# The first products of a hybrid decoder layer over half the positions, on four row tiles that are loaded first

## The chip, the cores and the metric

The kernel runs on the 8 cores of one Trainium2 chip. Each core executes the same program on its own data: it owns one block of 128 of the 1024 positions, and computes the layer's output for that block alone. The metric is the device time of one execution in microseconds (us), which is that of the slowest of the 8 cores. Nothing is exchanged between cores.

## The reference, cut to what matters

A decoder layer of width 1024 over 1024 positions, in float32. What the change touches is its head: the normed and modulated input `h`, and the first projection that reads it (512 columns of `w_in`, named lx here, which feed the recurrent mixer).

```python
def rms_norm(x, g):
    y = xf * lax.rsqrt(jnp.mean(xf * xf, axis=-1, keepdims=True) + EPS)
    return (y * g.astype(jnp.float32)).astype(x.dtype)
...
# h = RMSNorm(x) * (1 + scale_mix(c)) + shift_mix(c)      scale_mix, shift_mix = c @ w_mod (two of its six column blocks)
# u = h @ W_in                                            one projection, its columns split among three mixers
# A: convolution module   B: sparse attention   C: recurrent block (conv of width 4, gates, scan over all positions)
# merged = sum_b sigmoid(h @ W_merge + b)_b * y_b ;  x += gate_mix(c) * (merged @ W_out)
# x += gate_ffn(c) * SwiGLU(RMSNorm(x) * (1 + scale_ffn(c)) + shift_ffn(c)) ; final RMSNorm
```

The scan needs `h` of all earlier positions, so each core computes the head for up to 1024 positions, although it owns 128.

## The kernel before, in words

Everything is written by hand in five instruction streams, one for each engine (TensorE, ScalarE, VectorE, GpSimd and SyncE, which issues the loads); semaphores order them. The order of the code within a stream is the order of execution.

**Row tiles.** The input lies in 8 row tiles `X[:, i, :]` of 128 positions x 1024 channels. For each tile ScalarE squares and sums it (`square(i)`, L619) and takes the root (`root(i)`, L623); VectorE takes the reciprocal and scales the tile by it (`scale_x(i)`, L1370 and L1371); TensorE transposes it in 8 pieces into two PSUM banks (`turn_x(i)`, L921); and VectorE (even tiles and 7) or ScalarE (1, 3, 5, 6) copies it to `XT` (`turned_x(i)`, L1375 or L627), which holds 8 channel tiles k of 128 channels x 1024 positions. There are four pairs of banks, so tile i + 4 waits for the copy of tile i.

**Modulation.** Channel tile k needs its 128 scales and shifts. VectorE makes them from two tiles of `w_mod` (`WM`, loads 2k and 2k + 1) by one dot product each (`mod0_dot`, L1380), and `mod0_finish(k)` (L1395) raises `gsc_ready`. ScalarE then writes scale * XT + shift twice (`modulate`, L632): rounded to a short float format (`HH`) and in full (`HPL`). VectorE subtracts the two (`h_low`, L1401): `HL` is the low part. The weights of lx come in four units of two k tiles each; ScalarE makes their high half `HIU` (`hi`, L374), VectorE their low half `LOU` (`low`, L380).

**Products.** For each k, each half of the positions (`positions(0)` and `positions(1)`, 512 each) and each c of four column tiles, TensorE runs three products into PSUM bank c + 4 * half: high x high, low weight x high, high x low input (`lx_products`, L928). So k = 0 takes 12 products for each half, and k = 1 follows on its own `HL`. Banks 4 to 7 belong to the second half, banks 0 to 3 to the first, and the transposes use all eight before.

**Loads.** SyncE issues the 8 tiles of x (at most four at a time: tile i + 4 waits until tile i has landed), then the unit lx0, four tiles of `WM`, lx1, and so on. `WM` has 7 places.

After lx the same units of 512 KB stream through a ring for the other projections (kc, vc, ks, vs and so on, L966), then the recurrent block's gates, attention, the merge and the feed-forward part.

Of the kernel before, what the change touches and what calls it, by code (L numbers as in the profile page):

```python
# [25 lines left out]
P = 128  # L26
# [104 lines left out]
def build(nc):  # L131
# [17 lines left out]
    with ctx:  # L149
# [126 lines left out]
        def sm(a, n):  # L276
# [22 lines left out]
            att_mx att_ex key_pos key_ready tw_clear tw_ready tw_mm b_ready q2_plain q2_hi q2_lo mask_made  # L299
            pc_ready rexp_ready keys_mm keys_ex att_v rb_mm att_oo small_mm small_used g_diag fill_used gm_ready ln_sq  # L300
            ln_rec ln_rstd ln_norm ln_tanh ln_silu y_full att_hi att_lo merged_step mp_used g1_mm g1_ready g2_mm g2_ready
            mt_mm m_out x1_ready x1_sq x1_rstd x1_bias xn_ready x2t_mm h2_plain h2_hi h2_lo
            f_silu f_prod ft_mm f_hi f_lo fin_ready fin_sq fin_rstd fin_bias fin_row fin_act part_mm""".split()
        s = {n: sem(n) for n in names}
        raw_loaded = [sem(f"raw_loaded{i}") for i in range(NRL + NRLX)]

# [87 lines left out]


        HALF = NB // 2
        TURNED_BY_ACT, TURNED_BY_DVE = (1, 3, 5, 6), (0, 2, 4, 7)

        def positions(half):
            return slice(half * HW, (half + 1) * HW)  # L400

        def x_banks(i):

            b = 2 * ((i + 3) % 4)
            return flat[:, HW * b:HW * (b + 2)].rearrange("p (k n) -> p k n", k=KT)


# [47 lines left out]
        def _(sp):  # L455
# [15 lines left out]
            def load_unit(name):  # L471
                slot_free(sp, name, RAW_BEFORE)
                src = modr_d[int(name[3]), int(name[4])] if name.startswith("mod") else units_d[PE_USED[AT[name]] - 1]
                sp.dma_start(raw(name), src).then_inc(unit_landed(AT[name])[0], 16)
# [21 lines left out]
                sp.dma_start(GM[:, n, :], bmerge_d[n].partition_broadcast(P)).then_inc(s["bm_loaded"], 16)  # L496

            sp.dma_start(CROW[0:1, :], c_d.unsqueeze(0)).then_inc(s["c_loaded"], 16)
            for i in range(NB):
                load_x(i)  # L500
            load_unit("lx0")
            for k in range(KT):
                if k and k % 2 == 0:
                    load_unit(f"lx{k // 2}")
                load_mod0(2 * k)
                load_mod0(2 * k + 1)
# [104 lines left out]
        def _(act):  # L611
# [24 lines left out]
            act.wait_ge(s["cols_loaded"], 16)  # L636
            act.activation(SQ2[:, 0:1], col("valid"), ACT.Sqrt)
            act.wait_ge(s["const_step"], 1)
            for i in range(NB):
                square(i)  # L640
                root(i)
                if i >= 3 and i % 2:
                    turned_x(i - 2)
            turned_x(6)
            hi("lx0")
            act.wait_ge(s["x_sq"], NB)
            act.wait_ge(s["gsc_ready"], 1)
            act.wait_ge(s["xt_out_dve"], 2)
            act.wait_ge(s["xt_out_act"], 2)
            modulate(0, positions(0), 1)  # L650
            act.wait_ge(s["xt_out_dve"], len(TURNED_BY_DVE))
            act.wait_ge(s["xt_out_act"], len(TURNED_BY_ACT))
            modulate(0, positions(1), 1)
# [210 lines left out]

            square_parts([SQ2[:, m:m + 1] for m in range(3)], "x1_ready", "x1_sq")
            act.wait_ge(s["x1_sq"], 3)
            act.wait_ge(s["x1_bias"], 1)
            act.activation(RSTD[:, 0:1], SQ2[:, 2:3], ACT.Sqrt, bias=RTMP[:, 0:1]).then_inc(s["x1_rstd"], 1)

            for n in QK:  # L870
# [29 lines left out]
            act.activation(RTMP[:, 5:6], col("valid"), ACT.Sqrt)  # L900
            square_parts(SQF, "fin_ready", "fin_sq")
            act.wait_ge(s["fin_sq"], 3)
            act.wait_ge(s["fin_bias"], 1)
            act.activation(RTMP[:, 2:3], SQF[2], ACT.Sqrt, bias=RTMP[:, 1:2]).then_inc(s["fin_rstd"], 1)
            act.wait_ge(s["fin_rstd"], 2)
            act.activation(OUTR[:, 0:HW], XF[:, 0:HW], ACT.Identity, scale=RSTD[:, 1:2]).then_inc(s["fin_act"], 1)
# [3 lines left out]
        def _(pe):  # L910
            pe.wait_ge(s["ident_made"], 1)
            def turn_x(i):

                if i >= HALF:
                    on_act = i - HALF in TURNED_BY_ACT
                    pe.wait_ge(s["xt_out_act" if on_act else "xt_out_dve"], (TURNED_BY_ACT if on_act else TURNED_BY_DVE).index(i - HALF) + 1)
                if i == 3:
                    pe.wait_ge(s["c_out"], 1)
                pe.wait_ge(s["x_scaled"], i + 1)
                for k in range(KT):  # L920
                    last = pe.transpose(x_banks(i)[:, k, :], X[:, i, k * P:(k + 1) * P], IDENT[:])  # L921
                last.then_inc(s["xt_mm"], 1)
# [11 lines left out]
            for h in range(2):  # L934
                last = pe.matmul(PS[:, 4 + h, :], ONES[0:1, :], CROW[0:1, h * HW:(h + 1) * HW], start=True, stop=True)
            last.then_inc(s["c_mm"], 1)
            for i in range(NB):
                turn_x(i)

            pe.wait_ge(s["xt_out_act"], len(TURNED_BY_ACT))  # L940
            for k in range(KT - 1):
                wait_unit(pe, f"lx{k // 2}")
                for half in range(2):
                    if k == 0 and half:
                        pe.wait_ge(s["xt_out_dve"], len(TURNED_BY_DVE))
                    pe.wait_ge(s["h_lo"], half + 1 if k == 0 else 2 * k + 2)
                    for c in range(CC):
                        last = lx_products(c, k, half)
                if k % 2 == 1:
                    last.then_inc(s["w_mm"], 1)  # L950

# [402 lines left out]
        def _(dve):  # L1354
# [45 lines left out]
                dve.wait_ge(s["h_plain"], n)  # L1400
                dve.tensor_tensor(HL[:, k, ps], HPL[:, k, ps], HH[:, k, ps].bitcast(F32), ALU.subtract).then_inc(s["h_lo"], inc)  # L1401

            for i in range(NB):
                if i == 0:
                    dve.wait_ge(s["c_mm"], 1)
                    dve.tensor_copy(CROW[:], PS[:, 4:6, :].rearrange("p b n -> p (b n)")).then_inc(s["c_out"], 1)
                scale_x(i)
                if i >= 2 and i % 2 == 0:
                    turned_x(i - 2)
            mod0_dot(0)  # L1410
            mod0_dot(1)
            mod0_finish(0)
            low("lx0")
            h_low(0, positions(0), 1, 1)
            turned_x(NB - 1)
            mod0_dot(2)
            h_low(0, positions(1), 2, 1)
            mod0_dot(3)
            mod0_finish(1)
            for k in range(1, KT):  # L1420
                if k < KT - 1:
# [361 lines left out]
            for m, (a, e) in enumerate(PARTS):  # L1783
                dve.wait_ge(*((s["part_mm"], 1) if m == 1 else unit_used(f"wo{a // HW}3")))
                link(dve.tensor_tensor(X1[:, a:e], PS[:, WO_BANK[m], 0:e - a], G1B[:, a:e], ALU.mult))
                dve.tensor_tensor(X1[:, a:e], X1[:, a:e], XO[:, a:e], ALU.add).then_inc(s["x1_ready"], 1)
            bias_of([SQ2[:, m:m + 1] for m in range(2)], RTMP[:, 0:1], "x1_sq", "x1_bias")
            dve.wait_ge(s["x1_rstd"], 1)
            link(dve.reciprocal(RSTD[:, 0:1], RSTD[:, 0:1]))
            dve.tensor_scalar(SPREAD[:], IDENT[:], RSTD[:, 0:1], None, ALU.mult).then_inc(s["xn_ready"], 1)  # L1790
# [46 lines left out]
            for m, (a, e) in enumerate(PARTS):  # L1837
# [3 lines left out]
                dve.wait_ge(s["fin_ready"], m + 1)  # L1841
                if m == 0:
                    link(dve.tensor_tensor(XF[:, a:e], X1[:, a:e], FNB[:, a:e], ALU.mult))
            bias_of(SQF, RTMP[:, 1:2], "fin_sq", "fin_bias")
            link(dve.tensor_tensor(XF[:, HW:], X1[:, HW:], FNB[:, HW:], ALU.mult))
            dve.wait_ge(s["fin_rstd"], 1)
            dve.reciprocal(RSTD[:, 1:2], RTMP[:, 2:3]).then_inc(s["fin_rstd"], 1)
# [108 lines left out]
```

## Time and profile before

| | us |
|---|---|
| runs of the kernel before | 448.33 and 463.64, median 455.99 |
| the profiled execution, its own time | 451.31 |
| its span on the slowest core (core 5), first to last instruction | 449.6 |
| spans of the other cores | 440.9 to 447.3 |
| TensorE busy on core 5 | 410.9 (91% of the span) |
| VectorE, ScalarE busy | 344.2 (77%), 232.8 (52%) |

The profiled execution's time stands 1.7 us above its slowest core's span. All rows below are of core 5 unless they say otherwise; times in them are us from the first instruction of the core.

### The profile page before, as it was taken

The page shows a single profiled execution, that of the slowest core. Times are in us where ns is not written, and L with a number is a line of the kernel's source. Part 1 is how long each engine was busy: PE and PEld are TensorE (multiplying, and loading weights), DVE is VectorE, ACT ScalarE, POOL GpSimd, SP SyncE. Part 2 cuts the span into 40 slices and gives each one's busy share as a digit, 9 for nine tenths or more (in the row PEclk, how much of TensorE's full clock was granted, in tenths as well). Part 3 has the DMA queues.
Part 4 walks back from the last instruction along what each step waited for, and adds up shares of the span by engine and source line. Part 5 has one row for each costly group of instructions (what it writes and reads, how often), then busy time and mean ns, then how long its engine had stood idle before and what let it go on. Part 6 is the DMA issues. An engine that isn't in the chain of part 4 may idle for free.

```text
span 449.6 us, 5253 instructions; the slowest of 8 cores (440.9 to 449.6 us)
## 1 busy us (share of the span) xinstructions
PE 410.9 (91%) x1811; PEld 282.7 (63%) x1811; DVE 344.2 (77%) x613; ACT 232.8 (52%) x329; POOL 16.0 (4%) x65
## 2 busy tenths in 40 slices
PE   4759999999969998998999999799998999999973
PEld 1647888778738976654544344344466878888862
DVE  5788868799399766999879985526364999998854
ACT  3945557103443468375773333240154988868652
POOL 7400000000000100000000000000000000000000
PEclk9979999999969999999999999979999999999987
DMA  7999971114465399999967889759997899999911
GB/s 198 310 337 331 305 233 56 49 41 147 152 202 164 95 304 339 283 294 336 320 216 203 247 239 270 207 145 301 338 342 261 261 336 330 340 326 319 321 75 47
DMA packets 34429, 108.12 MB, mean 241 GB/s; under 512 B 7521, under 2 KB 8417, under 8 KB 34402
## 3 DMA queue, kind: packets, MB, share of 16 engines
q1 hardware_dynamic: 30242, 106.76, 75.0%
q10 hardware_dynamic: 4160, 1.03, 1.2%
q8 instruction: 14, 0.23, 0.2%
q14 instruction: 13, 0.11, 0.1%
HBM read 106.22 MB, written 0.52 MB: 237 GB/s over the span
## 4 chain that ended last, share of the span: by engine, by line
PE 67%; DMA 12%; DVE 11%; ACT 6%; issue 3%; SPq 1%; DVEq 0%; ACTq 0%
PE PS L1093 16%; PE PS L966 10%; PE PS L928 9%; PE PS L1076 8%; DMA RAWU<-units 6%; PE PS L1339 5%; PE PS L1293 3%; PE PS L1025 3%; PE PS L989 3%; PE PS L1179 3%; PE PS L1163 2%; DVE LOU L380 2%; DMA X<-x 2%; DMA WM<-mod 2%; DMA MP<-mod_rest 2%
## 5 line engine op out<-in xcount | busy, mean ns | idle before, releaser
L1093 PE MATMUL PS<-RAWU,OWNW 128*128 128x512 f32 x128 | 60.7, 608 | 0.7 <-DVE GM L1709 0.6
L1093 PEld LDWEIGHTS PS<-RAWU,OWNW 128*128 128x128 f32 x128 | 22.5, 189 | 26.0 <-issue 23.3
L380 DVE TENSOR_TENSOR LOU<-RAWU,HIU 128x1024 fp32r<-128x1024 f32 x25 | 29.8, 1220 | 11.0 <-ACT HIU L374 10.9
L828 ACT ACTIVATE PTR<-PS,SM 128x512 f32<-128x512 f32 x26 | 16.3, 684 | 34.1 <-PE PS L1163 27.2
L1380 DVE CUSTOM_DVE_ANT_0 MP<-MP,CROW,COLS 128x1024 f32<-128x1024 f32 x20 | 24.9, 1280 | 9.4 <-DMA MP<-mod_rest 9.4
L1527 DVE SCALAR_TENSOR_TENSOR CACC<-CVI,COLS,CACC 128x128 f32<-128x128 f32 x120 | 32.1, 342 | 0.0
L928 PE MATMUL PS<-HH,HIU 128*128 128x512 f32 x64 | 26.3, 411 | 4.5 <-DVE HL L1401 4.5
L374 ACT ACTIVATE HIU<-RAWU 128x1024 fp32r<-128x1024 f32 x25 | 25.6, 1053 | 4.2 <-DMA RAWU<-units 4.2
L928 PE MATMUL PS<-HH,LOU 128*128 128x512 f32 x64 | 26.1, 407 | 0.0
L928 PE MATMUL PS<-HL,HIU 128*128 128x512 f32 x64 | 25.9, 404 | 0.0
L380 DVE TENSOR_TENSOR LOU<-RAWU,HIX 128x1024 fp32r<-128x1024 f32 x19 | 22.7, 1220 | 1.0 <-ACT HIX L374 1.0
L989 PE MATMUL PS<-XR,WAX 128*128 128x512 f32 x32 | 17.0, 658 | 6.4 <-ACT RA L692 6.4
L966 PE MATMUL PS<-HH,HIU 128*128 128x512 f32 (+1 forms) x96 | 22.7, 378 | 0.0
L374 ACT ACTIVATE HIX<-RAWU 128x1024 fp32r<-128x1024 f32 x19 | 19.6, 1055 | 3.0 <-DMA RAWU<-units 3.0
L966 PE MATMUL PS<-HH,LOU 128*128 128x512 f32 (+1 forms) x96 | 21.2, 363 | 0.0
L966 PE MATMUL PS<-HL,HIU 128*128 128x512 f32 (+1 forms) x96 | 21.1, 362 | 0.0
L632 ACT ACTIVATE HH<-XT,SM 128x1024 fp32r<-128x1024 f32 (+1 forms) x9 | 10.3, 1149 | 20.4 <-DVE SM L1395 16.5
L1380 DVE CUSTOM_DVE_ANT_0 WM<-WM,CROW,COLS 128x1024 f32<-128x1024 f32 x16 | 20.4, 1279 | 0.3 <-DMA WM<-mod 0.3
L1076 PE MATMUL PS<-HIX,H2H 128*128 128x512 f32 x50 | 19.5, 391 | 0.0
L1076 PE MATMUL PS<-HIX,H2L 128*128 128x512 f32 x50 | 19.5, 389 | 0.0
L966 PEld LDWEIGHTS PS<-HH,HIU 128*128 128x128 f32 x96 | 16.8, 188 | 3.9 <-issue 1.2
L966 PEld LDWEIGHTS PS<-HH,LOU 128*128 128x128 f32 x96 | 16.9, 188 | 2.6
(317 smaller groups left out, 933.9 us busy)
## 6 DMA issues: line engine op xcount, KB each, us to landing
RAWU<-units SPq DMA_DIRECT2D x108, 512.0 KB, 9.3
MP<-mod_rest SPq DMA_DIRECT2D x20, 512.0 KB, 9.5
WM<-mod SPq DMA_DIRECT2D x16, 512.0 KB, 8.0
RAWY<-units SPq DMA_DIRECT2D x16, 512.0 KB, 9.6
RAWX<-units SPq DMA_DIRECT2D x16, 512.0 KB, 10.6
RAWU<-mod_rest SPq DMA_DIRECT2D x12, 512.0 KB, 8.3
X<-x SPq DMA_DIRECT2D x8, 512.0 KB, 6.7
GM<-b_merge SPq DMA_DIRECT2D x3, 512.0 KB, 7.5
```

The lines of the kernel that those rows point to most:

```text
L374: act.activation(high_half(name), raw(name), ACT.Copy).then_inc(s["w_hi"], 1)
L380: dve.tensor_tensor(low_half(name), raw(name), high_half(name).bitcast(F32), ALU.subtract).then_inc(s["w_lo"], 1)
L828: last = act.activation(PTR[:, t % 3, g, :], ps, ACT.Exp, bias=NEGB[:, block:block + 1])
L928: ins = pe.matmul(PS[:, c + 4 * half, :], w[:, k % 2, c * P:(c + 1) * P], h[:, k, positions(half)], start=(k == 0 and n == 0), stop=(k == ...
L966: last = pe.matmul(out, w[:, k, :], h[:, k, a:a + n], start=(i == 0), stop=(i == 3 * KT - 1))
L989: last = pe.matmul(PS[:, 6 + half, :], WAX[:, c % 2, a, :], XR[:, c % 2, half * HW:(half + 1) * HW], start=True, stop=True)
L1025: last = pe.matmul(flat[:, a:a + NCV], w[:, k, :], OWNW[:, k, :], start=(k == 0), stop=(k == KT - 1))
L1076: last = pe.matmul(out, h[:, k, :], w[:, i, cols], start=(n == 0), stop=(n == len(terms) - 1))
L1093: last = pe.matmul(out, h[:, k, first:first + P], w[:, i, :], start=(k == 0), stop=(k == nk - 1))
L1339: last = pe.matmul(PS[:, 6 + h, :], y[:, i % 2, f, :], w[:, 0, h * HW:(h + 1) * HW], start=(i == 0 and f == 0 and n == 0), stop=(i == NF - ...
L1380: return dve.tensor_tensor_reduce(w, w, CROW[:], 1.0, bias, ALU.mult, ALU.add, out)
L1527: ins = dve.scalar_tensor_tensor(CACC[:, c, :], src, w, CACC[:, c, :], ALU.mult, ALU.add)
```

## The change

The first weight unit's k = 0 is multiplied with the first half of the positions as soon as row tiles 0 to 3 are through, and tiles 4 to 7 follow behind these products.

- SyncE loads tiles 0 to 3, then `WM` 0 and 1 and lx0, each when one of the earlier tiles has landed, and only then tiles 4 to 7, each when one of these has landed.
- ScalarE does tiles 0 to 3 (squares, roots, the copies of tiles 1 and 3), then `HH` of k = 0 for the first half, the high half of lx0, and `HPL`; only then the squares and roots of tiles 4 to 7, with the copy of tile 5 between the root of 6 and the square of 7. It copies tile 7 instead of tile 6.
- VectorE does the dots of k = 0 between tile 3 and tile 4, then the low halves; then it scales tiles 4 to 7, with the dots of k = 1 and the copies of tiles 4 and 6 among them.
- TensorE turns tiles 0 to 3, then multiplies by terms: the four column tiles high x high, then low x high, then high x low, each term with its own wait; then it turns tiles 4 to 7, in two pairs of banks (4 to 7) instead of four; then the second half of k = 0.
- Two semaphores for biases at the end of the program become one, `bias_made`, which counts to 2.

```diff
-            for i in range(NB):
+            for i in range(HALF):
                 load_x(i)
+            for n in range(2):
+                sp.wait_ge(x_loaded[n], 16)
+                load_mod0(n)
+            sp.wait_ge(x_loaded[2], 16)
             load_unit("lx0")
-            for k in range(KT):
-                if k and k % 2 == 0:
+            sp.wait_ge(x_loaded[3], 16)
+            load_x(4)
+            sp.wait_ge(wm_loaded[0], 16)
+            load_x(5)
+            sp.wait_ge(wm_loaded[1], 16)
+            load_x(6)
+            sp.wait_ge(unit_landed(AT["lx0"])[0], 16)
+            load_x(7)
+            for k in range(1, KT):
+                if k % 2 == 0:
                     load_unit(f"lx{k // 2}")
...
-            for i in range(NB):
+            for i in range(HALF):
                 square(i)
                 root(i)
-                if i >= 3 and i % 2:
-                    turned_x(i - 2)
-            turned_x(6)
-            hi("lx0")
-            act.wait_ge(s["x_sq"], NB)
-            act.wait_ge(s["gsc_ready"], 1)
+                if i == 2:
+                    turned_x(1)
+            turned_x(3)
             act.wait_ge(s["xt_out_dve"], 2)
             act.wait_ge(s["xt_out_act"], 2)
-            modulate(0, positions(0), 1)
+            act.wait_ge(s["gsc_ready"], 1)
+            act.activation(HH[:, 0, positions(0)], XT[:, 0, positions(0)], ACT.Identity, bias=GSH0[:, 0:1], scale=GSC0[:, 0:1]).then_inc(s["h_hi"], 1)
+            hi("lx0")
+            act.activation(HPL[:, 0, positions(0)], XT[:, 0, positions(0)], ACT.Identity, bias=GSH0[:, 0:1], scale=GSC0[:, 0:1]).then_inc(s["h_plain"], 1)
+            for i in range(HALF, NB):
+                square(i)
+                root(i)
+                if i == 6:
+                    turned_x(5)
+            turned_x(7)
             act.wait_ge(s["xt_out_dve"], len(TURNED_BY_DVE))
             act.wait_ge(s["xt_out_act"], len(TURNED_BY_ACT))
             modulate(0, positions(1), 1)
...
+            for n, (w, h) in enumerate(((wh, HH), (wl, HH), (wh, HL))):
+                if n == 0:
+                    pe.wait_ge(s["w_hi"], SPLIT.index(AT["lx0"]) + 1)
+                    pe.wait_ge(s["h_hi"], 1)
+                elif n == 1:
+                    wait_unit(pe, "lx0")
+                else:
+                    pe.wait_ge(s["h_lo"], 1)
+                for c in range(CC):
+                    pe.matmul(PS[:, c, :], w[:, 0, c * P:(c + 1) * P], h[:, 0, positions(0)], start=(n == 0), stop=False)
+            for i in range(HALF, NB):
+                turn_x(i)
...
+            scale_x(0)
+            scale_x(1)
+            scale_x(2)
+            turned_x(0)
+            scale_x(3)
             mod0_dot(0)
+            turned_x(2)
             mod0_dot(1)
             mod0_finish(0)
             low("lx0")
             h_low(0, positions(0), 1, 1)
-            turned_x(NB - 1)
+            scale_x(4)
+            scale_x(5)
+            scale_x(6)
+            turned_x(4)
+            scale_x(7)
             mod0_dot(2)
-            h_low(0, positions(1), 2, 1)
+            turned_x(6)
             mod0_dot(3)
             mod0_finish(1)
+            h_low(0, positions(1), 2, 1)
```

ScalarE's stream before, from the root of tile 2 on (JUNK is the square's discarded output, SM the small statistics, `[waits ...]` the semaphores that an instruction waits on):

```order
L623 ACTIVATE SM<-SM 128x1 [waits x_sq]
L619 ACTIVATE JUNK,SM<-X 128x1024 [waits x_sq,x_loaded3]
L623 ACTIVATE SM<-SM 128x1 [waits x_sq]
L627 ACTIVATE XT<-PS 128x8x128 [waits xt_mm]
L619 ACTIVATE JUNK,SM<-X 128x1024 [waits x_sq,x_loaded0]
```

and now, from the copy of tile 1 on (the changed kernel has line numbers of its own):

```order
L640 ACTIVATE XT<-PS 128x8x128 [waits xt_mm]
L632 ACTIVATE JUNK,SM<-X 128x1024 [waits x_sq,x_loaded3]
L636 ACTIVATE SM<-SM 128x1 [waits x_sq]
L640 ACTIVATE XT<-PS 128x8x128 [waits xt_mm]
L661 ACTIVATE HH<-XT,SM 128x512 [waits gsc_ready,xt_out_act,xt_out_dve]
L374 ACTIVATE HIU<-RAWU 128x1024 [waits raw_loaded0]
L663 ACTIVATE HPL<-XT,SM 128x512
L632 ACTIVATE JUNK,SM<-X 128x1024 [waits x_sq,x_loaded0]
...
L636 ACTIVATE SM<-SM 128x1 [waits x_sq]
L640 ACTIVATE XT<-PS 128x8x128 [waits xt_mm]
L632 ACTIVATE JUNK,SM<-X 128x1024 [waits x_sq,x_loaded3]
```

The copy of tile 1 now stands ahead of the square of tile 3, the squares of tiles 4 to 7 stand behind `HPL`, and the copy of tile 5 ahead of the square of tile 7.

TensorE's stream now, from the last piece of tile 3 to the second half of k = 0 (before, all 64 transposes stood ahead of all products):

```order
L940 MATMUL PS<-IDENT,X 128x128 x7
L969 MATMUL PS<-HH,HIU 128x512 [waits h_hi,w_hi]
L969 MATMUL PS<-HH,HIU 128x512 x3
L969 MATMUL PS<-HH,LOU 128x512 [waits w_lo]
L969 MATMUL PS<-HH,LOU 128x512 x3
L969 MATMUL PS<-HL,HIU 128x512 [waits h_lo]
L969 MATMUL PS<-HL,HIU 128x512 x3
L940 MATMUL PS<-IDENT,X 128x128 [waits x_scaled,xt_out_dve]
L940 MATMUL PS<-IDENT,X 128x128 x7
L940 MATMUL PS<-IDENT,X 128x128 [waits x_scaled,xt_out_act]
```

The transposes of tiles 4 to 7 stand behind the 12 products, and those of 6 and 7 wait for the copies of 4 and 5.

## Rows read from the trace of the kernel before

**Rows 1.** The chain that ended last, in order of time: start, us, what.

```profile
37.73 38.33 PE PS L928 x168
76.06 10.88 PE PS L966 x48
...
113.58 6.93 DMA RAWU<-units
```

**Rows 2.** VectorE's timeline: start, us, engine, line, operation, shapes, idle before.

```profile
17.09 0.77 DVE L1371 TENSOR_SCALAR X<-X,SM 128x1024 f32<-128x1024 f32 x1
...
23.75 1.29 DVE L1380 CUSTOM_DVE_ANT_0 WM<-WM,CROW,COLS 128x1024 f32<-128x1024 f32 x1 [0.28 <-DMA WM<-mod]
...
24.99 1.28 DVE L1380 CUSTOM_DVE_ANT_0 WM<-WM,CROW,COLS 128x1024 f32<-128x1024 f32 x1
...
26.32 0.16 DVE L1395 TENSOR_TENSOR SM<-SM,COLS 128x1 f32<-128x1 f32 x1
...
28.79 1.22 DVE L1375 COPY XT<-PS 128x1024 f32<-128x1024 f32 x1
29.93 1.27 DVE L1380 CUSTOM_DVE_ANT_0 WM<-WM,CROW,COLS 128x1024 f32<-128x1024 f32 x1
...
31.67 0.69 DVE L1401 TENSOR_TENSOR HL<-HPL,HH 128x512 fp32r<-128x512 f32 x1 [0.46 <-ACT HPL L632]
...
33.59 0.16 DVE L1395 TENSOR_TENSOR SM<-SM,COLS 128x1 f32<-128x1 f32 x1
...
36.36 1.23 DVE L1401 TENSOR_TENSOR HL<-HPL,HH 128x1024 fp32r<-128x1024 f32 x1 [1.40 <-ACT HPL L632]
```

**Rows 3.** ScalarE's timeline.

```profile
13.11 1.06 ACT L619 ACTIVATE JUNK<-X 128x1024 f32<-128x1024 f32 x1
...
15.40 1.05 ACT L619 ACTIVATE JUNK<-X 128x1024 f32<-128x1024 f32 x1
...
16.57 0.29 ACT L623 ACTIVATE SM<-SM 128x1 f32<-128x1 f32 x1
16.77 1.04 ACT L619 ACTIVATE JUNK<-X 128x1024 f32<-128x1024 f32 x1
...
18.13 1.00 ACT L627 ACTIVATE XT<-PS 128x1024 f32<-128x1024 f32 x1
19.04 1.05 ACT L619 ACTIVATE JUNK<-X 128x1024 f32<-128x1024 f32 x1
...
23.65 1.05 ACT L374 ACTIVATE HIU<-RAWU 128x1024 fp32r<-128x1024 f32 x1
26.56 0.81 ACT L632 ACTIVATE HH<-XT,SM 128x512 fp32r<-128x512 f32 x1 [1.86 <-issue]
27.28 0.80 ACT L632 ACTIVATE HPL<-XT,SM 128x512 f32<-128x512 f32 x1
```

**Rows 4.** TensorE: the transposes between 12 and 14 us (line's answer: ns min/median/max, first and last start), then timeline.

```profile
L921 PE MATMUL PS<-IDENT,X x9: 421/421/421, 11.8 to 13.5; 128*128 128x128 f32 x9
...
23.62 1.06 PE L921 MATMUL PS<-IDENT,X 128*128 128x128 f32 x8 [0.93 <-DVE X L1371]
...
29.59 0.63 PE L928 MATMUL PS<-HH,LOU 128*128 128x512 f32 x1
30.01 0.63 PE L928 MATMUL PS<-HL,HIU 128*128 128x512 f32 x1
```

**Rows 5.** Stretches of core 5: TensorE busy (records), granted clock, DMA share, GB/s.

```profile
28.00:29.00 1.00, 0.00 (x0) 0.64 0.99 352
...
34.00:35.00 1.00, 1.00 (x4) 0.50 1.03 340
35.00:36.00 1.00, 1.00 (x5) 0.95 0.94 348
```

**Rows 6.** The load queue's timeline on SyncE: each of these loads waited until an earlier one had landed (X 4 for X 0, `WM` 6 for `WM` 2).

```profile
7.58 0.33 SPq L462 DMA_DIRECT2D X<-x  x1
...
26.98 0.33 SPq L469 DMA_DIRECT2D WM<-mod  x1
```

More of the change, by code:

```diff
@@ L301, in build @@
             ln_rec ln_rstd ln_norm ln_tanh ln_silu y_full att_hi att_lo merged_step mp_used g1_mm g1_ready g2_mm g2_ready
-            mt_mm m_out x1_ready x1_sq x1_rstd x1_bias xn_ready x2t_mm h2_plain h2_hi h2_lo
-            f_silu f_prod ft_mm f_hi f_lo fin_ready fin_sq fin_rstd fin_bias fin_row fin_act part_mm""".split()
+            mt_mm m_out x1_ready x1_sq x1_rstd xn_ready x2t_mm h2_plain h2_hi h2_lo
+            f_silu f_prod ft_mm f_hi f_lo fin_ready fin_sq fin_rstd bias_made fin_row fin_act part_mm""".split()
         s = {n: sem(n) for n in names}
@@ L396, in build @@
         HALF = NB // 2
-        TURNED_BY_ACT, TURNED_BY_DVE = (1, 3, 5, 6), (0, 2, 4, 7)
+        TURNED_BY_ACT, TURNED_BY_DVE = (1, 3, 5, 7), (0, 2, 4, 6)
+        BANK_BEFORE = {4: ("xt_out_dve", 1), 5: ("xt_out_act", 2), 6: ("xt_out_dve", 3), 7: ("xt_out_act", 3)}
         def positions(half):
@@ L402, in x_banks @@
         def x_banks(i):
-            b = 2 * ((i + 3) % 4)
+            b = 2 * ((i + 3) % 4) if i < HALF else 6 - 2 * (i % 2)
             return flat[:, HW * b:HW * (b + 2)].rearrange("p (k n) -> p k n", k=KT)
@@ L866, in _ @@
             act.wait_ge(s["x1_sq"], 3)
-            act.wait_ge(s["x1_bias"], 1)
+            act.wait_ge(s["bias_made"], 1)
             act.activation(RSTD[:, 0:1], SQ2[:, 2:3], ACT.Sqrt, bias=RTMP[:, 0:1]).then_inc(s["x1_rstd"], 1)
@@ L902, in _ @@
             act.wait_ge(s["fin_sq"], 3)
-            act.wait_ge(s["fin_bias"], 1)
+            act.wait_ge(s["bias_made"], 2)
             act.activation(RTMP[:, 2:3], SQF[2], ACT.Sqrt, bias=RTMP[:, 1:2]).then_inc(s["fin_rstd"], 1)
@@ L914, in turn_x @@
                 if i >= HALF:
-                    on_act = i - HALF in TURNED_BY_ACT
-                    pe.wait_ge(s["xt_out_act" if on_act else "xt_out_dve"], (TURNED_BY_ACT if on_act else TURNED_BY_DVE).index(i - HALF) + 1)
+                    evicted, n = BANK_BEFORE[i]
+                    pe.wait_ge(s[evicted], n)
                 if i == 3:
@@ L936, in _, with lx_step @@
             last.then_inc(s["c_mm"], 1)
-            for i in range(NB):
+            for i in range(HALF):
                 turn_x(i)
-            pe.wait_ge(s["xt_out_act"], len(TURNED_BY_ACT))
-            for k in range(KT - 1):
-                wait_unit(pe, f"lx{k // 2}")
-                for half in range(2):
[L944 to L948, printed above, removed]
+            wh, wl = halves("lx0", 2)
+            for n, (w, h) in enumerate(((wh, HH), (wl, HH), (wh, HL))):
[10 more added lines that the diff above has]
+                turn_x(i)
+            def lx_step(k, half, done):
+                wait_unit(pe, f"lx{k // 2}")
+                pe.wait_ge(s["h_lo"], done)
+                for c in range(CC):
+                    ins = lx_products(c, k, half)
+                return ins
+            lx_step(0, 1, 2)
+            for k in range(1, KT - 1):
+                for half in range(2):
+                    last = lx_step(k, half, 2 * k + 2)
                 if k % 2 == 1:
@@ L1401, in h_low @@
                 dve.tensor_tensor(HL[:, k, ps], HPL[:, k, ps], HH[:, k, ps].bitcast(F32), ALU.subtract).then_inc(s["h_lo"], inc)
[L1403 to L1409, printed above, removed]
+            dve.wait_ge(s["c_mm"], 1)
+            dve.tensor_copy(CROW[:], PS[:, 4:6, :].rearrange("p b n -> p (b n)")).then_inc(s["c_out"], 1)
+            scale_x(0)
[3 more added lines that the diff above has]
+            scale_x(3)
             mod0_dot(0)
+            turned_x(2)
             mod0_dot(1)
@@ L1786, in _ @@
                 dve.tensor_tensor(X1[:, a:e], X1[:, a:e], XO[:, a:e], ALU.add).then_inc(s["x1_ready"], 1)
-            bias_of([SQ2[:, m:m + 1] for m in range(2)], RTMP[:, 0:1], "x1_sq", "x1_bias")
+            bias_of([SQ2[:, m:m + 1] for m in range(2)], RTMP[:, 0:1], "x1_sq", "bias_made")
             dve.wait_ge(s["x1_rstd"], 1)
@@ L1843, in _ @@
                     link(dve.tensor_tensor(XF[:, a:e], X1[:, a:e], FNB[:, a:e], ALU.mult))
-            bias_of(SQF, RTMP[:, 1:2], "fin_sq", "fin_bias")
+            bias_of(SQF, RTMP[:, 1:2], "fin_sq", "bias_made")
             link(dve.tensor_tensor(XF[:, HW:], X1[:, HW:], FNB[:, HW:], ALU.mult))
```

## The prediction

> **What bounds the kernel now.** I read the spans and the granted clock of all cores first, then the chain that ended last, then the timelines of VectorE, ScalarE, TensorE and the load queue for the first 40 us. In the chain the reader is to see that the weight products start their unbroken run at 37.73 (168 products in 38.33 us, 0.228 us each), that the next projections follow on without a gap, and that TensorE's next wait is for a load which is itself issued only when TensorE's progress has freed a place [rows 1]. So whatever moves that start at 37.73 moves the end, and work that TensorE does before it counts only if it delays it.
>
> What sets 37.73 is a ladder of small steps. `HL` of k = 1 starts at 36.36 and is ready at 37.59 [rows 2]. It waits for ScalarE's modulation of k = 1, which waits for the scale of k = 1, made at 33.59 behind the dots of k = 1, and these stand behind the copy of tile 7 and the low halves of k = 0 [rows 2]. TensorE's 24 products of k = 0 are done by about the same time: they run at 0.427 us each at first (starts at 29.59 and 30.01, granted clock 0.50, which is 1.2 GHz) and the clock is back at 2.4 GHz only in the slice from 35 [rows 4, 5]. Starting half of them earlier thus gains nothing by itself. The ladder has to get shorter.
>
> **The change, part by part, as starts on core 5.** Loads first. Before, the first item (X 0) landed at 7.58 and the twelfth (`WM` 2) at 26.98, 1.76 us for each 512 KB [rows 6]. The change permutes the same items and always keeps three or more in flight, so I estimate `WM` 0, `WM` 1, lx0 at 14.9, 16.6 and 18.4, X 4 to X 7 at 20.2, 21.9, 23.7 and 25.3, and `WM` 2 as before. Each comes before its use below, so the loads cost nothing; the gain from an early `WM` 0 (its dot stood at 23.75, waiting for the load, [rows 2]) is real and goes into the next step.
>
> *Up to the first products.* The copy of tile 1 now stands ahead of the square of tile 3 on ScalarE. The transposes of tile 1 end at 13.5 + 0.42 = 13.92 [rows 4], so ScalarE waits, and the copy takes 0.91 from start to next start (18.13 to 19.04, [rows 3]): the square of tile 3 goes from 13.11 to 14.88. From a square's start to the root's end is 16.57 + 0.29 - 15.40 = 1.46, and from there to the scaled tile 17.86 - 16.86 = 1.00 [rows 2, 3]: tile 3 is scaled at 17.34. VectorE then: dot 0 (1.24 to the next start), copy of tile 2 (1.14), dot 1, and 1.33 after its start the scale [rows 2]: 17.3 + 1.24 + 1.14 + 1.33 = 21.0, where it was 26.32. ScalarE: `HH` at 21.25, the high half of lx0 at 21.97 and ready at 23.02, `HPL` at 22.9, ready at 23.7 [rows 3]. The first product starts at 23.1 instead of about 29.0. The low halves (24.2, 24.8) come before their terms. TensorE has then been idle since tile 3 ended at about 18.4. Before, an idle stretch of that kind (behind tile 7, from 23.62 + 1.06 = 24.68) took the clock down in the slice from 28 to 29 [rows 4, 5]; so I take 12 products at 0.427 = 5.1, to 28.2.
>
> *The cost.* The squares of tiles 4 to 7 used to be finished by 22. Now that of tile 4 starts behind `HPL`, at 23.6, and those of 5 and 6 follow at the pace of 15.40 to 16.77, 1.37 each [rows 3]; tile 6 is scaled at 28.8. The transposes of tile 4 stand behind the 12 products: 28.2 to 29.3; those of tile 5 end at 30.2. ScalarE then copies tile 5 before it may square tile 7, which starts at 30.2 + 0.91 = 31.1; the root is there at 32.6, tile 7 is scaled at 33.6. Behind it stand, in VectorE's stream, dot 2, the copy of tile 6, dot 3 and the scale of k = 1: 33.5 + 1.24 + 1.14 + 1.33 = 37.2, where it was 33.59. That is +3.6 on the ladder. From there nothing is changed (ScalarE is free of the second half's two modulations at 37.45): `HL` of k = 1 starts 2.77 behind, at 40.0, and k = 1 could start 1.37 behind that, at 41.35, instead of 37.73.
>
> *The clock once more.* The second half of k = 0 needs `HL` of that half: copy of tile 6 done at 36.0, `HH`, `HPL` to 37.5, `HL` to 38.3 (before: 31.67 + 0.69 = 32.36, [rows 2]). TensorE ends tile 7 at 34.7 and is idle to 38.35, much as before its first products of today, where the clock fell [rows 5]. At half speed the 12 products end at 38.35 + 5.1 = 43.5, at full speed by 41.1, ahead of the ladder. So the clock adds 0 to 2.2 to the 3.6, and the sum lies between +3.6 and +5.8. On core 5 before nearly all of the 24 products of k = 0 ran at half speed, from 29.0 to 35 [rows 4, 5], which is nearer to the upper end; a clock that rises within the 12 products takes something off. I take 1.4, so **+5.0**: k = 1 starts near 42.8. On the profiled execution 451.31 + 5.0 = 456.3 us. This execution stands between the two runs (448.33 and 463.64), near their median of 455.99, so I give **456.3**.
>
> *Edits at no cost.* Two pairs of banks instead of four: tile 6 waits for the copy of tile 4 (30.4) and tile 7 for the copy of tile 5 (31.1), and tile 7 is scaled only at 33.6. The order by terms changes starts only by what stands above. The joint bias semaphore counts two events that are 350 us apart.
>
> **A rule weighed.** The slow transposes start every 0.213 (nine of them in 1.7 us) and last 0.421, so a tile of 8 takes 7 x 0.213 + 0.42 = 1.91; that of tile 7 took 1.06 [rows 4]. In between TensorE did nothing but transposes, so the clock rose on them. The Trainium skill (TensorE: Matmul & The Clock Gate, Part 4: PE-mode transpose) says that transpose mode does not bring the full clock, as it does not count as busy in the same way. The trace disagrees for these float32 transposes. By the page tiles 4 to 7 and all products of k = 0 would run slow in the changed kernel, which is the second rival.
>
> **The rivals.** (a) *The clock holds* over the idle 34.7 to 38.35. Then the ladder alone decides: +3.6, 454.9 us. For it: the idle stretch is 3.65 here, and before, with TensorE idle from 24.68, the clock was still partly up in the slice from 28 to 29 [rows 5]. Against it: it did fall, and three idle stretches follow one another now. (b) *The clock never comes back while transposes and short product groups alternate.* Tile 4 then takes 28.2 to 30.1 and tile 5 ends at 31.8 (7 x 0.213 + 0.42 each), the square of tile 7 starts at 32.7, it is scaled at 35.2, turned at 37.1, copied at 38.1; `HL` of the second half is ready at 40.5, 12 slow products end at 45.6: +7.9, 459.2 us. It decides from the point where the second products end behind 41.35. For it: tiles 0 and 1 were turned at that pace. Against it: the later ones were not. (c) *Faster:* the ladder gets shorter, not longer. `WM` 3 lands about 1.5 after `WM` 2, at 28.4; if tile 7 were through by then, the scale of k = 1 stood at 29.7 and k = 1 at 33.8: -3.9, 447.4 us. It decides at 29.0 for the root of tile 7, 3.6 ahead of my 32.6; the order of ScalarE's stream speaks against it, as every step of it is a duration from a row. (d) *The delay is swallowed:* TensorE waits 6.93 for a load from 113.58 [rows 1], and if that load were bound by something else than TensorE's progress, the end would not move, 451.3 us. Against it: it is issued directly behind the end of the projection before it.
>
> **How the numbers follow.** The forecast (+5) 0.55, (a) 0.12, (b) 0.13, (c) 0.08, (d) 0.12. The cases span 447.4 to 459.2, and the same kernel's two runs lie 15 us apart, mostly upward of the profiled one. The range of 448 to 465 leaves out (c) and the tops. A measurement of this kernel tells about 2%, or 9 us, from no change. No case but (b) comes near +9; half of it and a tenth of the forecast's share make 0.12 for slower by over 2%; half of (c), 0.04, for faster; 0.84 for within 2%.
>
> **What would show it.** In the new profile: first product near 23.1 and at half clock; the dot of `WM` 0 near 17.3; the square of tile 7 at 31.1, directly behind the copy of tile 5; the scale of k = 1 near 37.2; granted clock 0.50 again before 38.35; k = 1 near 42.8; a gap of some 3.6 us in TensorE before the second half. I am wrong if the square of tile 7 starts before 29, if the loads of X 4 to X 7 land later than ScalarE reaches them, or if a later wait shrinks by what the start loses.

## The result, and the profile of the changed kernel

| | before | changed |
|---|---|---|
| median of the runs, us | 448.79 (10 runs) | 454.12 (11 runs) |
| profiled execution, slowest core's span, us | 451.31, 449.6 (core 5) | 453.42, 451.7 (core 2) |
| ratio of the times | | 1.0125, 95% interval 1.0101 to 1.0148 |

The kernel became slower by 5.6 us (1.25% of 448.79). The forecast was +5.0. The medians themselves differ by 5.3. That is less than the 2% that had been named as the bound of a clear difference; with this many runs it stands clear of no change. Runs in which the cores of one die (cores 0 to 3 or 4 to 7) ran at a lower granted clock (up to 502.17 us) are left out of this ratio; on the two chips of the experiments nearly every run, those of the kernel before included, was of that kind, so the ratios there compare slow runs with slow ones.

The chain that ended last, in order of time, of the changed kernel's core 2 (start, us, what); it answers to [rows 1]:

```profile
14.84 1.15 ACT JUNK L632 x2
...
22.96 5.43 PE PS L969 x12
28.39 1.76 PE PS L940 x16
...
31.09 1.15 ACT JUNK L632 x2
...
38.37 42.72 PE PS L947 x180
81.09 10.88 PE PS L1002 x48
...
118.14 6.89 DMA RAWU<-units
```

The reader is to see the new chain: 12 products (L969), then the transposes of tiles 4 and 5 (L940) behind them, then the square of tile 7 (L632). The second group of k = 0 starts at 38.37 and 180 products run from there without a gap; the wait for a load that stood at 113.58 stands at 118.14. It moved with the rest and did not shrink. Further on the picture is less clear. Counted from the first square and as means of the eight cores, these two executions are 6.1 us apart at the first product of the next projection and 3.5 at the last instruction. Their spans are 444.3 and 447.7 on the mean, and other executions of the changed kernel have up to 451.7, so whether some of the delay is really taken up behind this load stays open.

ScalarE's timeline of the same core, for [rows 3]:

```profile
13.92 1.02 ACT L640 ACTIVATE XT<-PS 128x1024 f32<-128x1024 f32 x1 [1.21 <-PE PS L940]
14.84 1.05 ACT L632 ACTIVATE JUNK<-X 128x1024 f32<-128x1024 f32 x1
...
23.52 1.04 ACT L632 ACTIVATE JUNK<-X 128x1024 f32<-128x1024 f32 x1
...
30.17 1.02 ACT L640 ACTIVATE XT<-PS 128x1024 f32<-128x1024 f32 x1 [2.46 <-PE PS L940]
31.09 1.05 ACT L632 ACTIVATE JUNK<-X 128x1024 f32<-128x1024 f32 x1
```

ScalarE waits 1.21 for tile 1's transposes before it may square tile 3, starts the square of tile 4 at 23.52, then stands still for 2.46 with tile 7 landed, because the copy of tile 5 is next in its stream.

VectorE, for [rows 2]: the first dot, the scale of k = 0, the scale of k = 1, and `HL` of k = 1.

```profile
17.22 1.27 DVE L1416 CUSTOM_DVE_ANT_0 WM<-WM,CROW,COLS 128x1024 f32<-128x1024 f32 x1
...
20.87 0.16 DVE L1431 TENSOR_TENSOR SM<-SM,COLS 128x1 f32<-128x1 f32 x1
...
32.59 0.16 DVE L1406 RECIPROCAL SM<-SM 128x1 f32<-128x1 f32 x1 [2.07 <-ACT SM L636]
...
37.12 0.16 DVE L1431 TENSOR_TENSOR SM<-SM,COLS 128x1 f32<-128x1 f32 x1
...
39.87 1.23 DVE L1437 TENSOR_TENSOR HL<-HPL,HH 128x1024 fp32r<-128x1024 f32 x1 [0.44 <-ACT HPL L645]
```

The scale of k = 0 comes 5.5 us earlier than in [rows 2], that of k = 1 3.5 us later. The 9 us in between have two parts of about equal size. VectorE waits 5.65 us there (1.03 before), 1.91 of it for the high half of lx0 and 2.07 for the root of tile 7. The rest is work that used to stand ahead of the first scale, above all the scaling of tiles 4 to 7.

TensorE's second group with the first product of k = 1, and the granted clock around it (columns as in [rows 5]):

```profile
38.37 0.77 PE L947 MATMUL PS<-HH,HIU 128*128 128x512 f32 x1 [3.62 <-DVE HL L1437]
...
42.82 0.39 PE L947 MATMUL PS<-HH,HIU 128*128 128x512 f32 x1
```

```profile
28.00:29.00 1.00, 1.00 (x10) 0.91 1.02 336
...
34.00:36.00 2.00, 0.75 (x7) 0.75 0.97 320
36.00:37.00 1.00, 0.00 (x0) 0.50 1.03 299
...
38.00:39.00 1.00, 0.63 (x2) 0.50 0.89 311
...
41.00:42.00 1.00, 1.00 (x4) 0.58 0.93 287
42.00:43.00 1.00, 1.00 (x6) 1.00 1.31 389
```

TensorE idles for 3.62 us behind tile 7, the clock goes from 2.4 to 1.2 GHz in it, and the 12 products of the second half take 4.45 us (38.37 to 42.82) instead of the 2.87 that they take at full speed (experiment e3 below). So k = 1 starts at 42.82, although its input is ready at 41.10.

### The profile page after: what moved, and what is told of

Same layout as the page of the kernel before. It is cut to its first block, busy times and chain, and to the rows that moved or that the text cites. A ratio compares the mean times of both kernels' runs of the same rounds, so it can differ in the third digit from the quotient of the medians.

```text
span 451.7 us, 5262 instructions; the slowest of 8 cores (444.0 to 451.7 us)
## 1 busy us (share of the span) xinstructions
PE 410.1 (91%) x1811; PEld 283.3 (63%) x1811; DVE 345.3 (76%) x613; ACT 233.4 (52%) x329; POOL 15.8 (3%) x65
## 3 DMA queue, kind: packets, MB, share of 16 engines
q10 hardware_dynamic: 4160, 1.03, 1.2%
## 4 chain that ended last, share of the span: by engine, by line
PE 70%; DVE 12%; DMA 8%; ACT 6%; issue 3%; SPq 0%; ACTq 0%; DVEq 0%
PE PS L1129 16%; PE PS L1002 10%; PE PS L947 9%; PE PS L1112 8%; DMA RAWU<-units 5%; PE PS L1375 5%; PE PS L1329 3%; PE PS L1061 3%; PE PS L1025 3%; DVE LOU L380 3%; PE PS L1215 2%; PE PS L1199 2%; DMA MP<-mod_rest 2%; PE PS L1168 1%; DMA X<-x 1%
## 5 line engine op out<-in xcount | busy, mean ns | idle before, releaser
L947 PE MATMUL PS<-HH,HIU 128*128 128x512 f32 x60 | 24.2, 404 | 3.6 <-DVE HL L1437 3.6
L947 PE MATMUL PS<-HH,LOU 128*128 128x512 f32 x60 | 24.0, 401 | 0.0
L947 PE MATMUL PS<-HL,HIU 128*128 128x512 f32 x60 | 23.9, 398 | 0.0
L1002 PEld LDWEIGHTS PS<-HL,HIU 128*128 128x128 f32 x96 | 16.9, 188 | 2.5
```

The lines of the kernel that those rows point to most:

```text
L947: ins = pe.matmul(PS[:, c + 4 * half, :], w[:, k % 2, c * P:(c + 1) * P], h[:, k, positions(half)], start=(k == 0 and n == 0), stop=(k == ...
L1002: last = pe.matmul(out, w[:, k, :], h[:, k, a:a + n], start=(i == 0), stop=(i == 3 * KT - 1))
```

## The experiments

The runs were made on two further chips, on which the kernel before itself takes 467.16 and 474.14 us, so only ratios and differences are compared across chips. I got the intervals of these ratios by resampling the runs of both kernels. The table gives, as means over the eight cores and counted from the start of the first square, when the scale of k = 1 is made, when the first product of k = 1 starts, and when the first product of the next projection (kc) starts, which is the end of TensorE's unbroken lx run.

| kernel | scale of k = 1 | first product of k = 1 | first kc product | ratio to before |
|---|---|---|---|---|
| before | 25.33 | 29.47 | 67.65 | 1 |
| changed | 29.38 | 35.65 | 73.75 | 1.0125 (1.0101 to 1.0148) |
| changed, again (e5) | 28.87 | 35.52 | 74.80 | 1.010 (1.006 to 1.012) |
| square of 7 first (e1) | 27.27 | 33.68 | 72.46 | 1.004 (1.000 to 1.006) |
| products behind tile 7 (e2) | 28.98 | 33.38 | 72.03 | 1.004 (1.000 to 1.009) |
| both (e7) | 26.74 | 31.33 | 71.03 | 1.004 (0.998 to 1.008) |
| idle time filled (e3) | 29.38 | 33.51 | 72.22 | 1.008 (1.004 to 1.013) |
| by columns (e4) | 31.12 | 36.93 | 75.54 | 1.016 (1.011 to 1.019) |
| before, loads only (e8) | 28.35 | 32.48 | 71.50 | 1.004 (1.000 to 1.008) |
| ladder first (e6) | 22.22 | 27.42 | 67.00 | 0.995 (0.990 to 0.999) |

On both of these chips cores 6 and 7, and in e5 to e7 also 4 and 5, ran at a third clock for stretches of 8 us and more (last section), which makes the kc column of e1 to e8 too large. These stretches begin behind the first product of k = 1, so the two columns ahead of kc are free of them. The intervals of the ratios reach 1.4 to 2.4 us to either side, so the ratios do not tell e1, e2, e7 and e8 apart; the columns from the traces do.

**e1: the square of tile 7 ahead of the copy of tile 5.**

```diff
             for i in range(HALF, NB):
                 square(i)
                 root(i)
-                if i == 6:
-                    turned_x(5)
+            turned_x(5)
             turned_x(7)
```

> The changed kernel, with the square and root of tile 7 ahead of the copy of tile 5 on ScalarE; nothing else. My theory (the ladder: the modulation of k = 1 is late because the square of tile 7 stands behind the copy of tile 5, and that behind the 12 products): the root of tile 7 comes near 29.2 instead of 32.55, VectorE then has tile 7 scaled near 31.4, and the scale of k = 1 comes near 35.1 instead of 37.12; everything behind it moves by 2.0 us, the ratio to the kernel before goes from 1.0125 to about 1.008. TensorE's idle stretch before the second half of k = 0 stays at 3.6 us, since both its ends move. The rival (the end is set by the clock at the second half alone, or by the loads of tiles 4 to 7): no change against the changed kernel, 1.0125.

Measured: the scale of k = 1 came 2.1 us earlier, and the first product of k = 1 2.0 earlier. The ratio was 1.004, better than the 1.008 expected, which lies outside its interval. ScalarE on core 2:

```profile
26.95 1.04 ACT L632 ACTIVATE JUNK<-X 128x1024 f32<-128x1024 f32 x1
...
29.39 1.02 ACT L640 ACTIVATE XT<-PS 128x1024 f32<-128x1024 f32 x1 [0.97 <-PE PS L939]
```

The square of tile 7 follows that of tile 6 by 1.37 and the copy waits instead. TensorE's idle stretch before the second group was 3.62, as expected. So the place of one instruction pair in ScalarE's stream is worth about 2 of the 5.6 us, and the rival (clock or loads alone) is out.

**e2: the first group of products behind the transposes of tile 7.**

```diff
-            wh, wl = halves("lx0", 2)
-            for n, (w, h) in enumerate(((wh, HH), (wl, HH), (wh, HL))):
-                ...
-                for c in range(CC):
-                    pe.matmul(PS[:, c, :], w[:, 0, c * P:(c + 1) * P], h[:, 0, positions(0)], start=(n == 0), stop=False)
             for i in range(HALF, NB):
                 turn_x(i)
+            wh, wl = halves("lx0", 2)
+            for n, (w, h) in enumerate(((wh, HH), (wl, HH), (wh, HL))):
+                ...
```

> The changed kernel, with the 12 products of the first half moved behind the transposes of tile 7, directly ahead of the second half; ScalarE, VectorE and SyncE as in the change. My theory (starting the first products early buys nothing, since they are done long before anyone needs them, and they hold up tiles 4 and 5): tile 4 is turned from 26.0, the scale of k = 1 comes 0 to 1.7 us earlier than 37.12, the 24 products of k = 0 run in one go from about 35; k = 1 starts between 41.0 and 43.5 (now 42.82), so the ratio lies between 1.008 and 1.014. The rival (early products are worth their 5.1 us of TensorE time, and the change loses in spite of them): k = 1 starts 4 to 5 us later, ratio about 1.023.

Measured: the scale 0.4 us earlier, the first product of k = 1 2.3 and kc 1.7 earlier, ratio 1.004, below the lower end of what I had expected but on its side; the rival's 1.023 is out by far. Taking back the early start of the first products, which is the point of the change, loses nothing. It gains, since the two groups then follow one another closely and the clock comes back within the first. Core 7:

```profile
35.00:36.00 1.00, 1.00 (x4) 0.50 0.92 332
36.00:38.00 2.00, 2.00 (x9) 0.87 1.03 338
38.00:40.00 2.00, 2.00 (x10) 1.00 0.91 309
```

The scale gains so little because the early products had done one useful thing: they brought the clock up for the transposes. Without them tiles 4 and 5 are turned at half speed, in 3.40 us instead of the 1.91 of the changed kernel. Core 2:

```profile
25.69 3.40 PE L940 MATMUL PS<-IDENT,X 128*128 128x128 f32 x16 [7.60 <-DVE X L1408]
```

and the changed kernel, core 2:

```profile
28.22 1.91 PE L940 MATMUL PS<-IDENT,X 128*128 128x128 f32 x16
```

**e3: TensorE's idle time filled.** Repeats of the first term are added to banks 0 to 3.

```diff
+            def fill(n):
+                for m in range(n):
+                    c = m % CC
+                    pe.matmul(PS[:, c, :], wh[:, 0, c * P:(c + 1) * P], HH[:, 0, positions(0)], start=False, stop=False)
             for i in range(HALF, NB):
                 turn_x(i)
+                if i == 6:
+                    fill(7)
+                if i == 7:
+                    fill(13)
```

> The changed kernel, with 7 more products between tiles 6 and 7 and 13 more between tile 7 and the second half, repeats of the first term added into banks 0 to 3 (so the recurrent mixer's input, and all that follows from it, is not the reference's). They fill TensorE's idle stretches and keep the clock up; nobody waits for them for more than a few tenths. My theory (ladder +3.6, and the second half at half clock on top): the granted clock stays 1.00 past 38.4, the 12 products of the second half take 2.75 instead of 4.45 us, k = 1 starts at the ladder's 41.2 to 41.4 instead of 42.82: 1.4 to 1.6 us gained, ratio about 1.009. The rival (the clock there costs nothing, as the ladder is the later of the two): unchanged, 1.0125.

Measured on core 2:

```profile
33.28 3.24 PE L973 MATMUL PS<-HH,HIU 128*128 128x512 f32 x13
37.15 0.47 PE L947 MATMUL PS<-HH,HIU 128*128 128x512 f32 x1 [0.63 <-DVE HL L1446]
...
40.02 0.47 PE L947 MATMUL PS<-HH,HIU 128*128 128x512 f32 x1
```

```profile
36.00:37.00 1.00, 0.51 (x3) 1.00 0.96 315
37.00:38.00 1.00, 0.85 (x4) 1.00 1.02 274
```

The clock stays at 1.00 and the 12 products take 2.87 us (37.15 to 40.02), on all eight cores within 0.01; in the changed kernel they took 4.45 to 5.25. The first product of k = 1 moved from 35.6 to 33.5 behind the first square, while the ladder stayed where it was (29.38). The clock at the second group costs 2.1 us by this, more than the 1.4 to 1.6 expected. The ratio of 1.008 agrees in size, but its interval overlaps that of the changed kernel, which was measured on another chip, so the traces carry this reading.

**e4: the first group column by column.**

```diff
-            wh, wl = halves("lx0", 2)
-            for n, (w, h) in enumerate(((wh, HH), (wl, HH), (wh, HL))):
-                ...
+            wait_unit(pe, "lx0")
+            pe.wait_ge(s["h_lo"], 1)
+            for c in range(CC):
+                lx_products(c, 0, 0)
```

> The changed kernel, with the 12 products of the first half in the old order, column tile by column tile, which has to wait for the low half of the input before the first of them. My theory (tile 4 is turned behind these products, so their start is what counts): they start near 24.9 instead of 22.96 and end near 30.0; tiles 4 and 5, the square of tile 7 and the scale of k = 1 come 1.5 to 1.9 us later; ratio about 1.0165. The rival (the order by terms is of no use): 1.0125.

Measured on core 2, the first product of the group, and the transposes of tiles 4 and 5 behind its last:

```profile
24.50 0.76 PE L947 MATMUL PS<-HH,HIU 128*128 128x512 f32 x1 [6.40 <-DVE HL L1430]
...
29.53 1.91 PE L940 MATMUL PS<-IDENT,X 128*128 128x128 f32 x16
```

The group starts at 24.50, the scale of k = 1 comes 1.7 us later on the mean, the ratio is 1.016 (1.0165 was expected). So the order by terms does bring 1.7 us, inside a change that costs more: the end of this group decides when tile 4 is turned.

**e5: the changed kernel on the chip of the next three.**

> The changed kernel itself, once more, on the same chip as the next three, so that their traces and times have it beside them. All theories: ratio to the kernel before 1.010 to 1.015; the scale of k = 1 comes 29.4 us behind the first square, as in its first trace (mean of the eight cores), and k = 1 starts near 42.8 on a typical core.

Measured 1.010. The scale of k = 1 came 0.5 earlier than in the first trace. Here the clock rose within the first group of products on every core, 3.2 to 4.6 us behind the first of them. In the first trace it did so on three cores (3, 6, 7), which have the scale at 28.5 to 29.1; on the other five it rose 5.2 to 6.0 behind the first product, and the scale stands at 29.6 to 30.0. A difference of 0.5 in this column, as that of e2, is thus no more than where the clock happened to rise.

**e6: the ladder first.** The early loads are used for the ladder and the products stay behind the transposes.

```diff
-        TURNED_BY_ACT, TURNED_BY_DVE = (1, 3, 5, 6), (0, 2, 4, 7)
+        TURNED_BY_ACT, TURNED_BY_DVE = (1, 3, 5, 6, 7), (0, 2, 4)
...
-            for i in range(NB):
+            for i in range(HALF):
+                load_x(i)
+            load_mod0(0)
+            load_mod0(1)
+            for i in range(HALF, NB):
                 load_x(i)
             load_unit("lx0")
...
-            for i in range(NB):
+            for i in range(HALF):
                 square(i)
                 root(i)
-                if i >= 3 and i % 2:
-                    turned_x(i - 2)
-            turned_x(6)
-            hi("lx0")
-            act.wait_ge(s["x_sq"], NB)
+            turned_x(1)
+            turned_x(3)
+            square(4)
+            root(4)
...
             modulate(0, positions(0), 1)
+            for i in range(5, NB):
+                square(i)
+                root(i)
+            turned_x(5)
+            hi("lx0")
+            turned_x(6)
+            turned_x(7)
...
             mod0_dot(0)
+            turned_x(2)
             mod0_dot(1)
             mod0_finish(0)
+            scale_x(4)
+            h_low(0, positions(0), 1, 1)
+            scale_x(5)
+            turned_x(4)
+            scale_x(6)
+            scale_x(7)
+            mod0_dot(2)
             low("lx0")
-            h_low(0, positions(0), 1, 1)
-            turned_x(NB - 1)
-            mod0_dot(2)
-            h_low(0, positions(1), 2, 1)
             mod0_dot(3)
             mod0_finish(1)
+            h_low(0, positions(1), 2, 1)
```

> The kernel before, with WM 0 and WM 1 loaded between X 3 and X 4, the dots of k = 0 in VectorE's idle time between tiles 3 and 4, and the squares of tiles 4 to 7 kept at the pace of their loads; ScalarE copies tiles 1, 3, 5, 6, 7, VectorE 0, 2, 4; all 24 products of k = 0 stand behind all transposes, as before. My theory (the start is set by the ladder, and TensorE's products before it are free): the root of tile 7 near 25.5, the scale of k = 1 near 31 (before 33.6), k = 1 near 35 (before 37.5): ratio about 0.9945, between 0.991 and 0.999 by what the clock does to the 24 products. The rival (getting first products early is what counts, the change only does it badly): no gain, 1.000, as its first product starts at 28 to 29 like before.

Measured: ratio 0.995, faster than either kernel. VectorE on core 2, the scale and `HL` of k = 1, then TensorE, the first product of all and the first of k = 1:

```profile
30.80 0.16 DVE L1405 TENSOR_TENSOR SM<-SM,COLS 128x1 f32<-128x1 f32 x1
...
33.70 1.23 DVE L1411 TENSOR_TENSOR HL<-HPL,HH 128x1024 fp32r<-128x1024 f32 x1 [0.40 <-ACT HPL L636]
```

```profile
29.73 0.50 PE L938 MATMUL PS<-HH,HIU 128*128 128x512 f32 x1 [1.11 <-ACT XT L631]
...
35.30 0.39 PE L938 MATMUL PS<-HH,HIU 128*128 128x512 f32 x1
```

The first product starts 21.85 us behind the first square on the mean of the eight cores, 6.4 later than in the changed kernel (15.42), and the kernel is faster by about 1.5%: the start of products is not what counts there. k = 1 starts at 35.30, where 35 was expected. But in this kernel TensorE has no slack left. `HL` of k = 1 is ready at 34.93, and k = 1 starts only when the 24 products of k = 0 are through, on all eight cores about 0.4 behind its input. They took 5.57 us, at full clock from the first one on; TensorE had waited only 1.11 behind its last transposes (core 2), against 4.33 before (core 5). In the changed kernel 12 products alone took up to 5.25 at half clock, so this gain also hangs on the clock.

**e7: e1 and e2 together.**

> The changed kernel, with both edits of the earlier runs: the square of tile 7 ahead of the copy of tile 5, and the 12 products behind tile 7. With one of them the scale of k = 1 came 2.1 us earlier, with the other 0.4 (mean of eight cores, counted from the first square). My theory (the square of tile 7 is held up by whichever is later of its place in ScalarE's stream and the copy of tile 5; with both gone, only the squares' late start at 23.6 is left): 2.6 us earlier than in the changed kernel; ratio 1.005 to 1.008, since the 24 products then stand together behind tile 7 and partly at half clock. The rival (the two edits remove the same thing): no more than 2.1.

Measured: the scale 2.6 us earlier than in the changed kernel's first trace, but only 2.1 earlier than in e5 beside it, and 0.5 earlier than in e1; ratio 1.004, just below the expected 1.005 to 1.008. With a spread of this size between cores and chips, the expected 2.6 and the rival's 2.1 aren't told apart. What remains between 26.74 and 25.33 I put down to the squares' late start, as VectorE still waits for the roots of tiles 4, 5 and 6 (0.24, 0.42 and 0.41 on core 2); no run takes it back by itself.

**e8: the kernel before with its loads reordered only.**

> The kernel before, with WM 0 and WM 1 loaded between X 3 and X 4 and nothing else changed. My theory (the ladder hangs on the root of tile 7, and the dots of k = 0 stand behind tile 7 in this order, so early weights are of no use while X 4 to X 7 land 3.5 us later): the scale of k = 1 comes 2 to 3 us later than in the kernel before, ratio 1.004 to 1.007. The rival (the ladder waits for WM 0, whose dot stood behind its load): no change or a small gain, 0.998 to 1.000.

Measured: the scale and the first product of k = 1 3.0 us later, ratio 1.004, with an interval that reaches down to 1.000. ScalarE on core 2 now waits for tile 4:

```profile
16.89 1.06 ACT L623 ACTIVATE JUNK<-X 128x1024 f32<-128x1024 f32 x1 [2.12 <-DMA X<-x]
```

The same loads that e6 is built on make the start of this kernel later. They are worth something only if the streams use the idle time that they open.

## Why the prediction was right

**What bounds the start.** That the ladder decides holds for the kernel before: on each of its eight cores k = 1 starts 8.71 or 8.72 us behind the first product, whether the granted clock is back at 1.00 by 32 (core 0) or only in the slice from 35 (core 5). In the changed kernel e1 moves only a square and e4 only an order of products ahead of tile 4, and both moved the end the way of the scale of k = 1. Starting the first products early gains nothing on balance (e2), although they keep the clock up for the transposes behind them. Where the ladder is shortened, TensorE's products are no longer free (e6).

**The working, step by step.** Forecast and measured on core 2: first dot 17.3 and 17.22, scale of k = 0 21.0 and 20.87, first product 23.1 and 22.96, its group's end 28.2 and 28.39, square of tile 7 31.1 and 31.09, scale of k = 1 37.2 and 37.12, idle stretch 3.65 and 3.62, k = 1 42.8 and 42.82. The durations came from rows of the kernel before and needed no correction, since the change only puts known instructions in another order. The loads landed before their use, as estimated: no square or dot behind tile 3 waited for one on any core.

**The ladder's term was sized too small against the other cores.** I had +3.6, from core 5. Its scale of k = 1 stood 25.9 behind its first square, the mean of the eight cores is 25.33; in the changed kernel the mean is 29.38, so the term is +4.05. At the start core 5 was not typical, because of its loads: its squares of tiles 1 and 2 waited 0.21 and 0.72 us for their tiles and its first dot 0.28 for `WM` 0, where on cores 2, 6 and 7 none of them waited. The changed kernel swallows such a wait, as its square of tile 3 stands behind the copy of tile 1: on core 7 the square of tile 2 waits 1.40, and that of tile 3 still starts 7.15 behind the first, as on core 6 without any wait. That core 5 was the slowest core had another reason, further on: its granted clock over the whole execution was the lowest (0.968), while core 0, with the scale of k = 1 at 26.12, had the shortest span (440.9).

**The clock's term was off in size.** I had put it between 0 and 2.2 and taken 1.4. It was 2.1: the first product of k = 1 stands 35.65 behind the first square and its input is ready at 33.55, and e3, where the clock holds, removes 2.1. The second group began at half speed on all eight cores and took 4.45 to 5.25 us. Rival (a) held nowhere. One reading behind this term was wrong: not nearly all of the 24 products of k = 0 ran at half speed on core 5 before, but 14; the other ten started every 0.23 us. And that slow stretch was no measure of a cost, as k = 1 waited for the ladder there.

Together +6.1 at the first kc product (67.65 to 73.75) and 5.6 in the time, for +5.0. The sum's bounds, 3.6 to 5.8, missed the first of these numbers. That the time came closer to the forecast than the start of the kc products did is not explained by any run.

**The base.** The forecast of 456.3 stood on a profiled execution of 451.31; the ten runs before have a median of 448.79, so the base was 2.5 too high and the effect too small, by 0.3 by the medians (0.6 by the ratio). Together they leave the forecast 2.2 above 454.12.

**The rivals.** (b), the clock down over all transposes, did not come: it rose at the end of the first group, in the slice from 28 to 29 on core 2. (c), faster, needed the root of tile 7 by 29.0; it came at 32.55, and e6 shows that the room was there (30.80 for the scale of k = 1, 29.7 in that rival's sum). (d), a delay swallowed by the wait for the load at 113.58, is out: it moved to 118.14 with 6.89 us left of 6.93.

**The rule weighed.** In e6 the clock rose on transposes alone. Core 2's granted clock, while TensorE turned tiles 5 to 7 and multiplied nothing:

```profile
23.65 4.96 PE L931 MATMUL PS<-IDENT,X 128*128 128x128 f32 x24 [1.28 <-DVE X L1381]
```

```profile
24.00:26.00 2.00, 1.95 (x10) 0.50 1.02 307
26.00:27.00 1.00, 1.00 (x7) 0.50 1.06 389
27.00:28.00 1.00, 1.00 (x7) 0.61 0.98 393
28.00:29.00 1.00, 0.62 (x6) 1.00 1.05 414
```

The Trainium skill (TensorE: Matmul & The Clock Gate, Part 4: PE-mode transpose) says that the full clock does not come on for transpose mode. The measurement is the opposite, and it decides, for float32 transposes that follow one another.

## What to carry to other kernels

Before a product is moved forward, ask what its later neighbours wait for: here TensorE had slack, and the kernel's start was a ladder of squares, copies and dots on ScalarE and VectorE, in which a strict order of instructions turned the earlier product into a delay of 4 us at the scale of k = 1. Read the ladder from the last instruction that releases the unbroken run back to the loads, and put every move into both streams that it passes. A long engine split into two groups with an idle stretch between them may pay for its clock twice, here 2.1 us on the mean. So count the second group at the lower level unless the stretch can be filled or the groups joined.

## What the runs showed of the hardware that I had not expected

On the two chips of the experiments the kernel before itself takes 467.16 and 474.14 us instead of 448.79. In the trace of e5 the granted clock of some cores stands at a third value while TensorE is busy throughout, here core 6:

```profile
50.00:60.00 10.00, 10.00 (x39) 0.81 0.85 262
```

A product of that core starts every 0.26 us, against 0.228 at the full clock, so the value is real. The Trainium skill (TensorE: Matmul & The Clock Gate, Part 1: The HAM clock gate) names a limit on peak current that takes a whole die to 13/16 of the clock once three of its cores run dense matmuls; the 0.81 agrees with that number. It fell on one die here: cores 0 to 3 stood at 1.00 in this stretch. But within the other die the cores were not alike: 6 and 7 stood at 0.81, 4 and 5 at 0.94 on the mean. On the chip of e1 to e4 cores 6 and 7 alone of their die went through such a stretch ahead of the kc products.

A group of 12 products of 512 columns has two prices that differ by more than the whole effect of many edits of this size: 2.87 us at 2.4 GHz, up to 5.25 at 1.2 GHz.
